# A hybrid trunk kernel: the order of the mixer stage's side work on ScalarE, VectorE and TensorE

## What was changed

Work is put in another order; no operation is added to the mixer or taken from it. On ScalarE the copy of projection 2 moves ahead of the filter magnitudes, the cast of IN[4] behind the gate functions, and the head root ahead of the copy of the new normaliser. On VectorE `normalised(0)` and `normalised(1)` each move behind a later split, `short_conv(2)` and `(3)` ahead of `weighted(2)` and `(3)`, `short_conv(4)` ahead of `hyena_gate(0)`, `short_conv(5)` right behind it, and the head squares behind `fft_product(3)`. On TensorE the counts of idle products around `ada_half(8)` go from 13 and 5 to 7 and 9.

```diff
@@ -1036,16 +1036,16 @@
             high(IN[2])
             take_proj(1, two_heads(qT, 0))
             high(IN[3])
+            take_proj(2, two_heads(qT, 1))
             eng.wait_ge(f_tap, 1)
             for r in range(2):
                 sc.activation(mags[:, r, :], taps[:, 2 * r, :], ACT.Abs)
                 sc.activation(magb[:, r, :], taps[:, 2 * r + 1, :], ACT.Abs).then_inc(f_abs, 1)
-            take_proj(2, two_heads(qT, 1))
-            high(IN[4])
             eng.wait_ge(g_in, 1)
             link(sc.activation(rowq[:, 2, :], rowq[:, 1, :], ACT.Abs))
             link(sc.activation(rowq[:, 3, :], rowq[:, 2, :], ACT.Exp, scale=-1.0))
             sc.activation(rowq[:, 8, :], rowq[:, 3, :], ACT.Ln, bias=C("one", ROWS)).then_inc(g_f, 1)
+            high(IN[4])
             take_proj(3, two_heads(kT, 0))
             high(IN[5])
             take_proj(4, two_heads(kT, 1))
@@ -1091,6 +1091,8 @@
             for d in range(NDIR):
                 eng.wait_ge(cs_ok, d + 1)
                 sc.copy(cout[:, d, :], bank[4 + d][:, :]).then_inc(cs_t, 1)
+            eng.wait_ge(hs_q, 1)
+            sc.activation(sml[:, 40:48], sml[:, 32:40], ACT.Sqrt, bias=C("eps"), scale=1.0 / HD).then_inc(hs_r, 1)
             eng.wait_ge(cs_ok, 3)
             eng.wait_ge(cv_ok, 6)
             sc.copy(new_n, bank[0][0:64, :]).then_inc(cs_t, 1)
@@ -1099,8 +1101,6 @@
                 eng.dma_start(o["n"][0, 0, d].rearrange("(a h) n -> a (h n)", a=1), new_n[32 * d:32 * d + 1, :]
                               ).then_inc(stored_n, 16)
             stage_rows(1)
-            eng.wait_ge(hs_q, 1)
-            sc.activation(sml[:, 40:48], sml[:, 32:40], ACT.Sqrt, bias=C("eps"), scale=1.0 / HD).then_inc(hs_r, 1)
             high(OUT[0])
             high(OUT[1])
             take_turned(1, None)
@@ -1414,8 +1414,6 @@
             v_.tensor_scalar(rowq[:, 0, :], bank[3][0:ROWS, 256:256 + P], gb[:, 0:1], None, ALU.add)
             v_.tensor_scalar(rowq[:, 1, :], bank[3][0:ROWS, 256 + P:256 + 2 * P], gb[:, 1:2], None, ALU.add).then_inc(g_in, 1)
             low(IN[4])
-            eng.wait_ge(ld_h2, 16)
-            normalised(0)
             low(IN[5])
             eng.wait_ge(g_f, 1)
             link(v_.scalar_tensor_tensor(rowq[:, 2, :], rowq[:, 1, :], 0.0, rowq[:, 8, :], ALU.min, ALU.subtract))
@@ -1437,8 +1435,10 @@
                                     rowq[:, 6, :].unsqueeze(1).to_broadcast([ROWS, NH, P]), -1.0,
                                     bc(C("head", ROWS), P), ALU.mult, ALU.mult).then_inc(g_mu, 1)
             low(IN[6])
+            eng.wait_ge(ld_h2, 16)
+            normalised(0)
+            low(IN[7])
             normalised(1)
-            low(IN[7])
             eng.wait_ge(g_col, 1)
             v_.tensor_copy(cols[:, :, 0:ROWS], bank[3][:, 256:512].rearrange("p (i n) -> p i n", i=4)[:, :, 0:ROWS]
                            ).then_inc(g_colt, 1)
@@ -1475,11 +1475,11 @@
             weighted(0)
             weighted(1)
             low(IN[12])
+            short_conv(2)
+            short_conv(3)
             weighted(2)
             weighted(3)
-            short_conv(2)
             low(IN[13])
-            short_conv(3)
 
             def fft_product(n):
 
@@ -1513,7 +1513,9 @@
 
             fft_product(0)
             low(IN[14])
+            short_conv(4)
             hyena_gate(0)
+            short_conv(5)
             eng.wait_ge(den_mm, 1)
             pden = bank[3][:, 256:272].rearrange("p (d r) -> p d r", d=NDIR)
             pint = bank[3][:, 272:280].rearrange("p (d h) -> p d h", d=NDIR)
@@ -1553,10 +1555,8 @@
             sq = hyT0[:, 0:2, :]
 
             fft_product(1)
-            short_conv(4)
             hyena_gate(1)
             head_rows(0)
-            short_conv(5)
             head_rows(1)
             fft_product(2)
             head_rows(2)
@@ -1567,10 +1567,10 @@
             ins.then_inc(kw_ok, 1)
             hyena_gate(2)
             head_rows(3)
+            fft_product(3)
             link(v_.tensor_tensor(sq, hall, hall, ALU.mult))
             v_.tensor_reduce(sml[:, 32:40], sq.rearrange("p g (h n) -> p (g h) n", h=NH), AX, ALU.add
                              ).then_inc(hs_q, 1)
-            fft_product(3)
             eng.wait_ge(ld_mg, 16)
             eng.wait_ge(tj_t, 15)
             link(v_.tensor_tensor(sigo, sigo, mgain.unsqueeze(1).to_broadcast([P, G, HW]), ALU.mult))
@@ -2055,9 +2055,9 @@
             ada_half(7)
             idle_products(1, 3)
             ada_cols(0)
-            idle_products(1, 13)
+            idle_products(1, 7)
             ada_half(8)
-            idle_products(1, 5)
+            idle_products(1, 9)
             ada_half(9)
             eng.wait_ge(modc_ok, 1)
             eng.wait_ge(ld_h, 16 * 5)
```

## What the kernel has to compute

```python
def short_conv3(x, w):
    L = x.shape[1]
    xp = jnp.pad(x, ((0, 0), (1, 1), (0, 0)))
    return xp[:, :L] * w[0] + xp[:, 1:L + 1] * w[1] + xp[:, 2:] * w[2]

def hyena_mixer(u, conv_w, w1, b1, w2, b2, w3, freq, d_skip):
    u = short_conv3(u, conv_w).astype(jnp.float32)
    v, x1, x2 = jnp.split(u, 3, axis=-1)
    h = hyena_filters(L, w1, b1, w2, b2, w3, freq)   # divided by its sum of magnitudes
    z = x1 * (long_conv(v, h[0]) + d[0] * v)
    z = x2 * (long_conv(z, h[1]) + d[1] * z)
    return z

# mLSTM: li, lf = gates, log_sigmoid(gates); scans over tokens; weighted scores q k^T; h = num / max(|den|, ...)
h = rmsnorm(h, ml_norm_g) * sigmoid(o)
y = concatenate([y_hy, h]) @ w_out
```

## The kernel as it stood

| | us |
|---|---|
| median of three runs | 1381.35 |
| lowest and highest run | 1373.79, 1381.67 |
| profiled execution, its own time | 1373.79 |
| its span | 1372.0 |

### Its profile

The page is one execution under the profiler, slowest core; times in us unless marked ns, Lnnn a source line. Parts: engine busy times, 40 slices in busy tenths (PEclk is TensorE's granted clock), DMA queues, the critical chain, the costliest instruction groups (busy, mean ns, idle before and its releaser), DMA issues.

```text
span 1372.0 us, 16270 instructions
## 1 busy us (share of the span) xinstructions
PE 1316.4 (96%) x6307; PEld 1029.4 (75%) x6307; DVE 1045.7 (76%) x1011; ACT 816.6 (60%) x920; POOL 67.9 (5%) x69
## 2 busy tenths in 40 slices
PE   5999998999999989999999999999999999999997
PEld 2576556788886777788888888888888888888875
DVE  0584687544456764788998898998988988988996
ACT  2444324544335374677767777776777777777663
POOL 1101000000001000000000000000000000000370
PEclk9999999999999999999999999999999999999999
DMA  9979997855556543599999999999999999999992
GB/s 349 348 254 290 335 326 259 277 190 188 191 185 203 199 151 132 176 325 364 366 351 351 345 347 366 365 349 339 346 355 362 365 355 332 349 363 366 340 352 92
DMA packets 290341, 408.14 MB, mean 297 GB/s; under 512 B 15329, under 2 KB 223484, under 8 KB 290194
## 3 DMA queue, kind: packets, MB, share of 16 engines
q1 hardware_dynamic: 282048, 391.23, 83.9%
q0 software_dynamic: 2944, 8.47, 1.9%
q10 hardware_dynamic: 5266, 7.34, 1.7%
HBM read 401.99 MB, written 1.87 MB: 294 GB/s over the span
## 4 chain that ended last, share of the span: by engine, by line
PE 84%; DVE 7%; DMA 5%; ACT 2%; issue 1%; SPq 1%; DVEq 0%; POOL 0%; ACTq 0%
PE bank L1917 81%; DMA raw<-in_w_ada 2%; DVE w_lo L550 2%; DMA raw<-in_ev_w_in 2%; PE bank L2267 2%; ACT arena L1178 1%; PE bank L1975 1%; ACT w_hi L543 1%; SPq L657 1%; DMA Gb<-gate_rows 0%; DVE Gb L1355 0%; PE bank L2388 0%; PE bank L2425 0%; DVE x L1659 0%; DVE arena L1658 0%
## 5 line engine op out<-in xcount | busy, mean ns | idle before, releaser
L550 DVE TENSOR_TENSOR w_lo<-raw,w_hi 128x2048 fp32r<-128x2048 f32 (+1 forms) x238 | 548.8, 2308 | 167.4 <-ACT w_hi L543 165.6
L543 ACT CAST w_hi<-raw 128x2048 fp32r<-128x2048 f32 (+1 forms) x238 | 451.5, 1898 | 127.6 <-PE bank L1917 82.5
L1917 PE MATMUL bank<-w_hi,x_hi 128*128 128x512 f32 x1072 | 431.2, 402 | 9.0 <-issue 2.7
L1917 PE MATMUL bank<-w_lo,x_hi 128*128 128x512 f32 x1072 | 420.3, 392 | 0.0
L1917 PE MATMUL bank<-w_hi,x_lo 128*128 128x512 f32 x1072 | 419.4, 391 | 0.0
L1917 PEld LDWEIGHTS bank<-w_hi,x_hi 128*128 128x128 f32 x1072 | 201.3, 188 | 55.0 <-issue 12.2
L1917 PEld LDWEIGHTS bank<-w_hi,x_lo 128*128 128x128 f32 x1072 | 201.6, 188 | 45.2
L1917 PEld LDWEIGHTS bank<-w_lo,x_hi 128*128 128x128 f32 x1072 | 201.7, 188 | 38.8 <-issue 0.2
L550 DVE TENSOR_TENSOR w_lo<-arena,w_hi 128x2048 fp32r<-128x2048 f32 x88 | 203.0, 2307 | 33.1 <-ACT w_hi L543 32.8
L543 ACT CAST w_hi<-arena 128x2048 fp32r<-128x2048 f32 x88 | 168.3, 1912 | 28.5 <-PE bank L1917 28.5
L1917 PE MATMUL bank<-w_hi,g_hi 128*128 128x512 f32 x440 | 175.0, 398 | 3.4 <-DVE g_lo L1616 3.4
(11 more groups left out here) (298 smaller groups left out, 948.5 us busy)
## 6 DMA issues: line engine op xcount, KB each, us to landing
raw<-in_moe_w SPq DMA_DIRECT2D x352, 512.0 KB, 5.5
arena<-in_moe_w SPq DMA_DIRECT2D x176, 512.0 KB, 5.6
raw<-in_w_ada SPq DMA_DIRECT2D x96, 512.0 KB, 6.5
raw<-in_ff_w SPq DMA_DIRECT2D x66, 512.0 KB, 4.5
raw<-in_ev_w_in SPq DMA_DIRECT2D x28, 512.0 KB, 8.0
raw<-in_at_w_qkv SPq DMA_DIRECT2D x12, 512.0 KB, 5.2
raw<-in_ev_w_out SPq DMA_DIRECT2D x8, 512.0 KB, 5.7
Gb<-gate_rows POOLq DMA_DIRECT2D x8, 512.0 KB, 5.1
```

The source lines that it names most:

```text
L543: nc.scalar.copy(w_hi[:, t % SPL, c], place[:, c]).then_inc(hi_ok, 1)
L550: nc.vector.tensor_tensor(w_lo[:, t % SPL, c], raw_slot(n)[0][:, c], w_hi[:, t % SPL, c].bitcast(F32), ALU.subtract).then_inc(lo_ok, 1)
L1917: return pe.matmul(out, lhsT, rhs, start=start, stop=stop)
```

## Forecast, written ahead of the run

One chain through every engine was taken to bound the kernel up to about 232 us, TensorE afterwards. Terms +3.9 +2.2 +2.4 -1 +0.7 summed to about +8 us, giving 1389 us, range 1379 to 1399.

## Timing with the edit

Run time went up by 0.87%.

| | before | after |
|---|---|---|
| median, us | 1380.17 | 1390.65 |
| lowest and highest run, us | 1373.79, 1381.67 | 1389.34, 1392.73 |
| profiled execution, us | 1373.79 | 1390.67 |
| its span, us | 1372.0 | 1388.9 |

The kernel became slower: the ratio of the times is 1.0087, with a 95% interval of 1.0057 to 1.0116, or 10.5 us between the medians. The profiled execution of before is its lowest run, 6.4 us under its median, and that of after lies at its median; so the two traces stand 16.9 us apart, and as far as the medians tell, the part of that above 10.5 us is a difference between executions and not the change.

What follows compares the result with a forecast made beforehand.

Steps and rivals of the forecast that it cites:

- The first transform held about 2.2 us: VectorE before the first transform: two short convolutions, ten operations of 0.69 us, precede weighted(2) and (3); +2.2 us.
- The second transform slips 2.4 us more: VectorE before the second transform: short_conv(4), ahead of hyena_gate(0), stalls for shifted rows landing near 171 us; +2.4 us.
- The late magnitudes, with gates and filter normalisation, cost 3.9 us: ScalarE and VectorE: magnitudes and next tile's split 3.0 us later, gate chain and normalised(0) about 1 us; +3.9 us.
- The two convolutions that leave VectorE's tail give back only 1 us: VectorE's tail, near 173 to 183 us: two convolutions of 3.4 us leave, but TensorE's transform fills most; -1 us.
- the early wait for the head root costs 0.7 us: Head root, moved earlier: the early wait for it was put at +0.7 us.
- The other side: Strongest opposing way: shifts land early, ScalarE's 7.4 us tile wait swallows the first term, shorter tail counts fully; about 1376 us.

## Afterwards

### Why the prediction was right, and where its sizes were not

It forecast 1389 us, about 8 us more than before, and the kernel took 1390.65 us, 10.5 us more. The direction and the total held, but the total in part by luck. The terms were read from the trace of before, and against that trace the changed kernel's ends 16.9 us later, twice the forecast: the hold ahead of the first transform was sized too small and the clock had no term. That the measured difference comes near 8 us all the same is due to the median of before, which lies 6.4 us above its profiled execution.

**The main cause.** VectorE runs its instructions in the order written. The change puts short convolutions, whose shifted rows come by a transfer that landed 10.2 and 11.3 us after its issue, ahead of short work that TensorE needs and that was ready: the weighted scores and the first gate. VectorE stood 4.99 and 2.73 us for those rows, and TensorE 6.46 and 2.03 us for VectorE. With the convolutions in the changed order but waiting for no transfer, the kernel took 1382.7 us instead of 1390.65; with all four put back it took 1382.9 us, though VectorE still stood 3.29 us for the rows, as no work that TensorE then waited for was behind it. So nearly 8 of the 10.5 us hang on it. The Trainium skill, on the page TensorE: Matmul & The Clock Gate, section "Architectural detail: the array is 16× 32×32, not 1× 128×128", calls the queues of ScalarE and VectorE strict FIFO; the trace agrees, with 4.99 us in which VectorE did nothing.

**The first transform held about 2.2 us, since ten convolution operations precede the weighted scores that it waits for.** This step was mis-sized: the wait was 6.46 us. It counted VectorE's own time and took the shifted rows as landed, as they had been before. But the early part of the change delayed their issue by 5.8 us and the weight tile ahead of them by only 2.6 us, so VectorE came first and waited. Without the landing the hold was 0.52 us, so VectorE's own time cost less than the term and the landing nearly all.

**The second transform slips 2.4 us more because the last shift lands near 171 us.** The mechanism was right; the rows came at 176 us, and the hold was 2.03 us beyond the delay that was already there. The 171 us took the landing of the larger transfers, 11.1 us; the small ones, issued last, took 12.6 us at the median in the trace of before, and with the change they were issued behind a convolution that had itself waited. What the step missed is that the two holds hang together: with only the first pair of convolutions put back, the last shift was issued later and the second hold grew to 11.27 us, and the kernel took 1395.7 us, no less than with the whole change.

**The late magnitudes, with gates and filter normalisation, cost 3.9 us.** The size is close: with these put back alone the kernel took 1386.2 us, 4.4 us less, though the intervals overlap. The step at which TensorE waits was another: the prediction had it wait for the split of the next weight tile, and it waits 2.61 us one step earlier, for the magnitudes themselves; the split, for which it had waited 1.08 us, is then ready. A new wait of 1.06 us ahead of the first filter spectrum is that for the filter normalisation. Part of this delay acts through the shifts above, and is not a sum of its own beside them.

**The two convolutions that leave VectorE's tail give back only 1 us, and the early wait for the head root costs 0.7 us.** VectorE does get room in the trace: where the convolutions had been, it now idles 4.48, 1.09 and 1.63 us for TensorE. But from the start of the third transform to the turning of the rows for the output projection the kernel took 25.78 us, against 25.67 before; so the two terms together gave back nothing, where the forecast had 0.3 us. VectorE's work from the third transform's product to the last gate took 22.96 us instead of 21.87; a wait of 1.20 us for TensorE now stands where the moved squares had been. The head root cost elsewhere: ScalarE waited 3.47 us for the squares ahead of it, and TensorE 2.73 us for the rows staged behind it. That wait itself added nothing to what VectorE held, since TensorE still waited 1.27 us for VectorE after it; but the output projection then began at a granted clock of 0.50, and the trace loses 1.7 us there. The same wait is in all six kernels with another part of the change undone or altered, which keep the moved root and squares, and in five of them the output projection began as slowly. That the wait is the reason is argued and not shown, as no run took these two moves by themselves.

**No term for the clock.** The prediction let TensorE's products behind a hold run at their old speed. In the changed kernel's trace they ran at a granted clock of 0.53 to 0.58, close to 1.2 GHz, after 2.03 to 6.46 us without work: 3.49 and 3.59 us for the four products of a transform, against 1.88 and 1.96 before, so about 1.6 us more for each. The Trainium skill, on the page TensorE: Matmul & The Clock Gate, in Part 1, "What's actually happening", tells of a gate that halves TensorE's clock when it has been idle; these rows agree. In the trace, the too small hold and the missing clock term are made up only in part: the wait for the split of the weight tile IN[12] took up some of the early delay (5.8 us at 143 us) and left 3.1 us.

**The other side.** The way to 1376 us needed the 7.4 us in which ScalarE waited for a tile to swallow the early delay, early landings, and a shorter tail that counts in full. The wait swallowed 2.7 us, and the landings were late.

### What to carry to other kernels

On an engine that runs in order, work that waits for a transfer belongs behind everything that another engine already waits for; before moving it up, compare the landing of its data, in the new schedule, with the moment the engine reaches it, since issue and use need not be delayed alike. When one hold is removed, look at what the freed order does to the issue of the next transfer: putting back the first pair of convolutions alone gained nothing (1395.7 us against 1390.65), the second alone nothing clear (1390.2 us), and all four 7.75 us. And price a new gap on TensorE with the products that follow it, not by its length alone: here four products took up to 1.6 us longer behind one.

### What the runs showed of the hardware that was not expected

A wait of nearly the same length on TensorE is not always followed by the slow clock. Ahead of `ada_half(8)`, at 37 us, it waited 2.59 us in the changed kernel, with seven idle products there, and 0.32 us before, with thirteen. TensorE in the changed kernel, then in the one with `short_conv(2)` and `(3)` put back:

```profile
37.26 1.93 PE L1917 MATMUL bank<-raw,condz 128*32 128x512 f32 x8 [2.59 <-DMA raw<-in_w_ada]
```

```profile
37.11 1.06 PE L1917 MATMUL bank<-raw,condz 128*32 128x512 f32 x8 [2.57 <-DMA raw<-in_w_ada]
```

Of the four profiled executions with a wait of 2.43 to 2.59 us there, the nine idle products behind it took 4.21 us in two, at a granted clock of 0.50, and 2.34 and 2.35 us in the other two, at 1.00. And in the trace of before, TensorE waited 2.63 us for the split of the weight tile IN[12] and went on at a granted clock of 1.00:

```profile
148.12 0.47 PE L1917 MATMUL bank<-w_hi,x_hi 128*128 128x512 f32 x1 [2.63 <-DVE w_lo L550]
```

So a trace of one execution can carry a loss that another lacks. The first input projection began at 44.76 and 44.55 us in the two slow ones and at 41.73 and 41.58 us in the two others, against 41.15 us before; of the 3.6 us by which it started later in the trace of the changed kernel, some 3 are of that kind. The later delay does not follow from it alone: with `short_conv(2)` and `(3)` put back, `ada(11)` began at 150.74 us, later than the 149.32 us of the changed kernel.
